# A new order for the jobs that fill the gaps of a delta-rule scan, with two score groups leaving PSUM through ScalarE

## The edit

The five attention groups are taken in the order 4, 0, 1, 2, 3. The score products of a group are issued in the order key half 0 map 0, key half 0 map 1, key half 1 map 0, key half 1 map 1 (a map has its own 64 rows of the operands). Masking and the minimum are a step of their own on VectorE (`se`); for the first two groups ScalarE first copies the scores out of PSUM. In `x6`/`t6` the eight products are issued first, then the eight transposes. The warm-up products ahead of `p5` are gone, as is the product of the first chunk with the zero state. ScalarE takes the eviction of `p6`. The values' SiLU is done for the first 768 columns head by head in the projection stage, for the rest in one go at chunk 4. The fillers of the scan have a new order.

```diff
@@ -52,6 +52,8 @@
 LAM0 = 0.8 - 0.6 * math.exp(-0.3 * 0)
 BLK = 32
 WARM = 12
+GROUPS = (H, 0, 1, 2, 3)
+TURN = {g: n for n, g in enumerate(GROUPS)}
 PAIRS = [(slice(64 * u, 64 * u + BLK), slice(64 * u + BLK, 64 * (u + 1))) for u in range(2)]
 ROW = 384
 GROUP = 4 * KD * P
...
@@ -181,12 +183,23 @@
         if 1 <= q <= H:
             s += [("kn", q - 1)]
         s += after.get(q, [])
-
-    def scores(g, m):
-        return [("sc", g, m, 0), ("sc", g, m, 1)]
-
-    def across(g):
-        return [("at", g, 0), ("at", g, 1)]
+        if q > H:
+            s += [("vs", q - 1 - H)]
+
+    def scores(n):
+        return [("sc", GROUPS[n], m, i) for i in range(2) for m in range(2)]
+
+    def leave(n):
+        return [("se", GROUPS[n], m, i) for i in range(2) for m in range(2)] + [("mx", GROUPS[n], 0), ("mx", GROUPS[n], 1)]
+
+    def across(n):
+        return [("at", GROUPS[n], 0), ("at", GROUPS[n], 1)]
+
+    def expd(n):
+        return [("ex", GROUPS[n], 0), ("ex", GROUPS[n], 1)]
+
+    def mixed(n):
+        return [("ca", GROUPS[n]), ("cb", GROUPS[n])]
 
     def turned(c):
         return [("vt", c), ("kt", c)]
...
@@ -194,29 +207,29 @@
     s += [("binit",)]
     for c in range(NB):
         s += [("R", c), ("kk", c)] + ([("xown",)] if c == 1 else [])
-    s += [("tin",)]
+    s += [("tin",), ("vs", H - 1)]
     s += [("vb", h, 0) for h in range(H)] + [("z", h) for h in range(H)]
-    s += [("qb", h) for h in range(H)] + [("kt", 0), ("kt", 1)]
-    s += [("solve", 0, BLK - 1), ("tout", 0, 4)] + scores(0, 0) + [("tout", 4, 6)] + scores(0, 1)
-    s += [("x5", 0), ("x5", 1), ("p5", 0), ("p5", 1)] + [("x6", 0), ("t6", 0), ("x6", 1), ("t6", 1), ("convb", 0), ("convb", 1), ("p6", 0), ("convb", 2), ("convb", 3)]
-    s += scores(1, 0) + [("mx", 0, 0), ("mx", 0, 1), ("vt", 0), ("ex", 0, 0), ("ex", 0, 1)]
-    fill = {(0, 0): ([("vt", 1), ("p6", 1)], [("ca", 0)]), (0, 1): (scores(1, 1) + [("x6", 2), ("t6", 2)], [("cb", 0)]),
-            (0, 2): ([("x6", 3), ("t6", 3)], [("mx", 1, 0), ("ex", 1, 0), ("qconv", 0)]),
-            (1, 0): (across(0), [("mx", 1, 1)]), (1, 1): ([("p6", 2)] + scores(2, 0), [("ex", 1, 1), ("qconv", 1)]),
-            (1, 2): (turned(2) + [("p6", 3)], [("ca", 1), ("cb", 1)]),
-            (2, 0): (scores(2, 1), [("mx", 2, 0), ("qconv", 2)]), (2, 1): (across(1), [("ex", 2, 0), ("mx", 2, 1)]),
-            (2, 2): (turned(3) + scores(3, 0), [("ex", 2, 1), ("qconv", 3), ("ca", 2)]),
-            (3, 0): (scores(3, 1), [("cb", 2), ("mx", 3, 0)]), (3, 1): (across(2), [("ex", 3, 0), ("mx", 3, 1), ("qconv", H)]),
-            (3, 2): (turned(4) + scores(4, 0), [("ex", 3, 1), ("ca", 3)]),
-            (4, 0): (scores(4, 1), [("cb", 3), ("mx", 4, 0)]), (4, 1): (across(3), [("ex", 4, 0), ("mx", 4, 1)]),
-            (4, 2): (turned(5) + [("l2q", 0), ("l2q", 1)], [("ex", 4, 1), ("ca", 4), ("sg_in",)]),
-            (5, 0): ([], [("cb", 4), ("qn",)]), (5, 1): (across(4) + [("av", 0)], []), (5, 2): (turned(6) + [("Rq", NB - 2), ("av", 1)], []),
-            (6, 0): ([("kq", 6), ("av", 2)], []), (6, 1): ([("av", 3), ("o", 6)], []), (6, 2): (turned(7) + [("Rq", NB - 1), ("sgk",), ("ha", 0), ("ha", 1)], [("an",)]),
-            (7, 0): ([("kq", 7), ("sgv",)], []), (7, 1): ([("woa", 0), ("woa", 1), ("o", 7)], [])}
+    s += [("qb", h) for h in range(H)] + [("kt", 0), ("kt", 1), ("vt", 0), ("vt", 1)]
+    s += [("solve", 0, BLK - 1), ("tout", 0, 6)] + scores(0) + [("x5", 0), ("x5", 1)] + scores(1)[0:2] + [("p5", 0), ("p5", 1)] + scores(1)[2:4]
+    s += [("x6", 0), ("t6", 0), ("x6", 1), ("t6", 1)] + leave(0) + expd(0) + [("convb", 0), ("p6", 0)]
+    s += leave(1) + [("convb", 1), ("p6", 1), ("convb", 2), ("convb", 3)]
+    fill = {(0, 1): ([("vt", 2), ("x6", 2), ("t6", 2)], []), (0, 2): ([("kt", 2)] + scores(2), expd(1) + mixed(0)),
+            (1, 0): (across(0), leave(2)), (1, 1): ([("vt", 3), ("p6", 2)], []), (1, 2): ([("kt", 3)] + scores(3), expd(2) + mixed(1) + [("qconv", 0)]),
+            (2, 0): (across(1), leave(3)), (2, 1): ([("vt", 4), ("x6", 3), ("t6", 3)], []),
+            (2, 2): ([("kt", 4)] + scores(4) + [("av", 0)], expd(3) + mixed(2) + [("qconv", 1)]),
+            (3, 0): (across(2), leave(4)), (3, 1): ([("vt", 5), ("p6", 3)], []),
+            (3, 2): ([("kt", 5), ("av", 1)], expd(4) + mixed(3) + [("qconv", 2)]),
+            (4, 0): (across(3), [("qconv", 3)]), (4, 1): ([("av", 2)], [("cs",), ("qconv", H)]),
+            (4, 2): ([("kt", 6)], mixed(4)),
+            (5, 0): ([("l2q", 0), ("l2q", 1)] + across(4), []), (5, 1): ([("vt", 6)], [("sg_in",), ("qn",)]),
+            (5, 2): ([("kt", 7), ("av", 3)], []),
+            (6, 0): ([("Rq", NB - 2), ("kq", 6)], []), (6, 1): ([("Rq", NB - 1), ("vt", 7)], []),
+            (6, 2): ([("o", 6), ("kq", 7), ("sgk",), ("ha", 0), ("ha", 1)], []),
+            (7, 0): ([("sgv",)], [("an",)]), (7, 1): ([("woa", 0), ("o", 7)], []), (7, 2): ([("woa", 1)], [])}
     for c in range(NB):
         for n, job in enumerate(("ks", "vn", "sa")):
             jobs, then = fill.get((c, n), ([], []))
-            s += [(job, c)] + jobs + then
+            s += ([(job, c)] if c or n else []) + jobs + then
     s += [("state_out",), ("woa", 2), ("woa", 3), ("hb", 0), ("hb", 1), ("gn",)]
     s += [("wo", n) for n in range(KD)]
     for layer in range(2):
...
@@ -728,8 +742,6 @@
                             mm = pe.matmul(b[lo, BLK * n:BLK * (n + 1)], low_all[hi, 16 * g + n, lo], inv_all[hi, 16 * g + n, hi], start=True, stop=True)
                 elif kind == "p5":
                     g = args[0]
-                    for n in range(WARM // 2):
-                        pe.matmul(b[:, 0:P], ones[:, :], ones[:, :], start=True, stop=True)
                     wait_evicted(pe, "x5", g)
                     pe.wait_ge(solved, 4)
                     for n in range(16):
...
@@ -743,10 +755,10 @@
                     assert JOB["t6", p] == J + 1
                     pe.wait_ge(evicted[(J + 1) % 8], (J + 1) // 8)
                     for n in range(8):
+                        last = pe.matmul(b[0:HALF, HALF * n:HALF * (n + 1)], low_all[HALF:P, 8 * p + n, 0:HALF], inv_all[HALF:P, 8 * p + n, HALF:P], start=True, stop=True)
+                    last.then_inc(job_full, 1)
+                    for n in range(8):
                         m = 8 * p + n
-                        last = pe.matmul(b[0:HALF, HALF * n:HALF * (n + 1)], low_all[HALF:P, m, 0:HALF], inv_all[HALF:P, m, HALF:P], start=True, stop=True)
-                        if n == 7:
-                            last.then_inc(job_full, 1)
                         mm = pe.transpose(b_of("t6", p)[0:HALF, HALF * n:HALF * (n + 1)], inv_all[0:HALF, m, 0:HALF], ident[0:HALF, 0:HALF])
                 elif kind == "p6":
                     p = args[0]
...
@@ -758,17 +770,19 @@
                     c = args[0]
                     src = kT if kind == "kt" else vT
                     if kind == "vt":
-                        pe.wait_ge(silu_done, 2 * H)
+                        pe.wait_ge(silu_done, 2 * H if (c + 1) * P <= CHUNKS[0][0] else 2 * H + 1)
                     for h in range(H):
                         mm = pe.transpose(b4(*st)[:, h, :], src[:, h, c * P:(c + 1) * P], ident[:, :])
                 elif kind == "ks":
                     c = args[0]
-                    if c:
-                        wait_evicted(pe, "sa", c - 1)
+                    wait_evicted(pe, "sa", c - 1)
                     mm = heads(st, lambda h: kT[:, h, c * P:(c + 1) * P], lambda h: state[:, h, :])
                 elif kind == "vn":
                     c = args[0]
-                    wait_evicted(pe, "ks", c)
+                    if c:
+                        wait_evicted(pe, "ks", c)
+                    else:
+                        wait_evicted(pe, "vt", c)
                     wait_evicted(pe, "p6", c // 2)
                     mm = heads(st, lambda h: inv[c][:, h, :], lambda h: v_beta[c % 2][:, h, :])
                 elif kind == "sa":
...
@@ -801,12 +815,12 @@
                             mm = pe.matmul(b[32 * h:32 * (h + 1), 0:n], qa[r, h, 0:32], kaT[r, h, 512 * i:512 * i + n], start=True, stop=True)
                 elif kind == "at":
                     g, i = args
-                    pe.wait_ge(a_done, g + 1)
+                    pe.wait_ge(a_done, TURN[g] + 1)
                     for n in range(4 * i, min(4 * i + 4, NB if g < H else L_HALO // P)):
-                        mm = pe.transpose(b4(*st)[:, n - 4 * i, :], prob[g % 2][:, 0, n * P:(n + 1) * P], ident[:, :])
+                        mm = pe.transpose(b4(*st)[:, n - 4 * i, :], prob[TURN[g] % 2][:, 0, n * P:(n + 1) * P], ident[:, :])
                 elif kind == "av":
                     h = args[0]
-                    for g in range(H + 1):
+                    for g in (h, H):
                         for i in range(2):
                             wait_evicted(pe, "at", g, i)
                     pe.wait_ge(halo_zero, 1)
...
@@ -1002,12 +1016,24 @@
```

(83 more changed lines are left out.)

## The computation

```python
# differential attention, 4 heads, 2 maps each, 64 wide
s = einsum('bqhmd,bkhmd->bhmqk', q, k) * DA ** -0.5 + bias   # then causal mask
p = softmax(s, axis=-1)
a = p[:, :, 0] - lam * p[:, :, 1]
out_a = einsum('bhqk,bkhe->bqhe', a, v)
# gated delta rule in chunks (WY form), 4 heads, 128 x 128 state
t_inv = triangular_solve(eye + L, eye)
v_new = t_inv @ v_beta - (t_inv @ (k_beta * exp(g))) @ S
o = q_dec @ S + attn @ v_new
S = S * exp(g_last) + k_dec.T @ v_new                        # one step per chunk
```

## Where the time went without the edit

| what | value |
|---|---|
| time, median of 3 runs | 821.4 us |
| time of the profiled execution | 818.81 us |
| its span on the slowest core | 817.0 us |
| spans of the 8 cores | 810.6 to 817.0 us |
| busy in the span: TensorE, VectorE, ScalarE | 754.1, 365.0, 237.6 us |
| TensorE busy in 300 to 450 us | 129.74 of 150.00 us |
| granted TensorE clock, mean over the span | 0.939 |
| granted clock in the 10 us stretches from 300 to 400 us | 0.67, 0.50, 0.84, 0.50, 0.93, 1.00, 0.66, 0.78, 0.71, 0.83 |
| the same from 400 to 430 us | 1.00, 1.00, 1.00 |

### Profiler output for the unedited kernel

The page is one execution under the profiler, slowest core; times in us unless marked ns, Lnnn a source line. Parts: engine busy times, 40 slices in busy tenths (PEclk is TensorE's granted clock), DMA queues, the critical chain, the costliest instruction groups (busy, mean ns, idle before and its releaser), DMA issues. The chain is left out here.

```text
span 817.0 us, 13369 instructions; the slowest of 8 cores (810.6 to 817.0 us)
## 1 busy us (share of the span) xinstructions
PE 754.1 (92%) x5596; PEld 714.5 (87%) x5596; DVE 365.0 (45%) x884; ACT 237.6 (29%) x533; POOL 109.2 (13%) x142
## 2 busy tenths in 40 slices
PE   4999999999999989987798999999998879999993
PEld 3899999988999975755798999999998879999993
DVE  2844317396558985384353212211159933212101
ACT  4641212257545225346341200000020352000001
POOL 1133412212201000000000034000008400000000
PEclk9999999999999966687998999999999899999997
DMA  8815250610003600002178994358996205865403
GB/s 272 277 54 176 76 150 7 208 49 31 1 1 104 192 20 15 1 1 103 33 237 291 311 354 186 143 187 291 336 325 233 90 1 207 301 221 206 149 1 26
DMA packets 15452, 119.85 MB, mean 147 GB/s; under 512 B 1772, under 2 KB 4080, under 8 KB 8608
## 3 DMA queue, kind: packets, MB, share of 16 engines
q1 hardware_dynamic: 13712, 107.46, 39.8%
q0 software_dynamic: 1680, 11.54, 4.5%
HBM read 117.23 MB, written 2.67 MB: 147 GB/s over the span
## 5 line engine op out<-in xcount | busy, mean ns | idle before, releaser
L571 PE MATMUL bank<-xn_room,big 128*128 128x160 f32 (+1 forms) x800 | 103.0, 288 | 0.0
L571 PEld LDWEIGHTS bank<-xn_room,big 128*128 128x128 f32 x800 | 101.1, 191 | 0.0
L1645 DVE TENSOR_TENSOR xn_room<-bank,xn_room 128x160 f32<-128x160 f32 (+1 forms) x44 | 13.6, 309 | 124.6 <-PE bank L571 113.4
L1733 POOL TENSOR_TENSOR wl<-ring,wh 128x1040 fp32r<-128x1040 f32 x17 | 45.2, 2669 | 128.8 <-ACT wh L918 128.7
L593 PE MATMUL bank<-xh,wh 128*128 128x384 f32 (+2 forms) x320 | 59.0, 327 | 0.0
L1185 ACT ACTIVATE xn_room<-xn_room 128x160 f32<-128x160 f32 (+1 forms) x44 | 14.3, 325 | 145.5 <-DVE xn_room L1645 145.5
L571 PE MATMUL bank<-xn_room,ring 128*128 128x160 f32 (+1 forms) x432 | 56.5, 288 | 0.0
L593 PE MATMUL bank<-xh,wl 128*128 128x384 f32 (+2 forms) x320 | 55.8, 317 | 0.0
L593 PE MATMUL bank<-xl,wh 128*128 128x384 f32 (+2 forms) x320 | 55.2, 315 | 0.0
L571 PEld LDWEIGHTS bank<-xn_room,ring 128*128 128x128 f32 x432 | 54.9, 191 | 0.0
L593 PEld LDWEIGHTS bank<-xh,wh 128*128 128x128 f32 x320 | 50.9, 191 | 3.9 <-issue 3.3
(11 more groups left out here) (384 smaller groups left out, 1313.6 us busy)
## 6 DMA issues: line engine op xcount, KB each, us to landing
big<-in_w_gu SPq DMA_DIRECT2D x13, 2048.0 KB, 14.1
ring<-in_w_in SPq DMA_DIRECT2D x28, 520.0 KB, 4.6
big<-in_w_dn SPq DMA_DIRECT2D x8, 1408.0 KB, 7.1
ring<-in_w_gu SPq DMA_DIRECT2D x5, 2048.0 KB, 11.7
gdn_room<-in_w_gu SPq DMA_DIRECT2D x4, 2048.0 KB, 10.2
ring<-in_w_dn SPq DMA_DIRECT2D x4, 1408.0 KB, 7.0
gdn_room<-in_w_dn SPq DMA_DIRECT2D x4, 1408.0 KB, 7.0
ring<-in_w_pw SPq DMA_DIRECT2D x2, 2048.0 KB, 10.7
```

The lines of the kernel that those rows point to most:

```text
L571: mm = pe.matmul(out[0][:, u * E:u * E + E - c0], w[:, 2 * (j % 2) + u, k, :], xf[:, k, c0:E], start=(k == 0), stop=(k == KD - 1))
L1645: dve.tensor_tensor(g, b[:, 0:E - c0], r, ALU.mult).then_inc(gate_scaled, 1)
L1733: pool.tensor_tensor(wl[:, s, :], w_raw[:, s, :], wh[:, s, :].bitcast(F32), ALU.subtract).then_inc(wl_done, 1)
```

## A guess before measuring

TensorE's order was taken to bound the kernel from block solve to last state update (428.06 us). Savings of 23 us plus the new order, partly given back in later chunks, put that update near 398 to 402: 795 us, range 781 to 812.

## Measured

New time over old: 0.9605, so faster.

The changed kernel takes 788.5 us (median of 8 runs, 787.36 to 789.96) against 821.1 us for the kernel before in the same measurement (median of 5 runs, 819.81 to 823.05): a ratio of 0.9605, 95% interval 0.9588 to 0.9621, so 32.6 us less. Three more runs of the kernel before took 840 to 844 us, and runs like these, in which the cores of a die went slower at a lower clock, are left out of the comparisons.

What follows compares the result with a forecast made beforehand.

Steps and rivals of the forecast that it cites:

- the 23 us that were forecast: Sum of TensorE work taken off its path: warm-up products, joins, overlapping score products and the dropped first state product.
- Joins: Block joins on TensorE: products ahead of transposes take 1.8 us, 1.6 us less each; 8 us at the clock granted.
- Maps' score products: Score products on TensorE: if row halves overlap, a group of four falls from 4 to 2 us, 8 us for four groups.
- Warm-up products: TensorE before the two second joins: removing the warm-up products saves 2.93 us each, 5.9 us.
- The rival that was forecast: Without warm-ups the clock stays low through the scan: chunks about 17 us, time 826 us; chance of slower 0.06.
- The dropped product with the zero state: First chunk's state product on TensorE: dropping it gives about 1.5 us.
- The first update: First state update, at the scan's start: should come near 311 us instead of 331.
- the earlier eviction of the inverses: Before the first update: the inverses' eviction no longer stands behind convolutions and scores; no size of its own given.
- The chunks: Seven chunks from first to last state update: 12.5 us each instead of 13.9, last update near 398 to 402 us.
- VectorE's mixing: Later chunks: mixing between state update and key-product eviction puts 2.5 to 4 us on the chain, giving part back.

## Afterwards

### Why the prediction was right, and which of its terms were not

The forecast was 795 us, 781 to 812; the kernel takes 788.5 us, from 821.1 us. The direction and the place were right: everything lies between the end of the block solve and the last state update, and the dense layers behind simply begin earlier. That the total came within 7 us is in part luck: the first update gained 5 us less than was forecast and the chunks 10 us more.

**The main cause.** Ahead of the first state update the gain is TensorE work that was saved. In the scan about half of it is saved work too, and the rest is that TensorE idles less and runs at the upper clock, as no step of the recurrence stands any longer behind a filler that waits. Three savings were undone in the new order: joins with products and transposes in turn, score products issued map by map, warm-up products back. Together that makes the stretch from the block solve to the output projection 138.9 us (130.5 to 140.9 us on the single cores), against 121.8 us after the change and 155.2 us before. So 17.1 us are these savings (one by one 11.5, 4.5 and 1.0 us), and 16.3 us are the rest of the change. The savings are 13.2 of the 14.6 us won ahead of the first update, and 4.4 of the 20.0 us won in the scan.

The other 15.6 us in the scan are not the order's waits alone. On one core, with the three savings undone, TensorE's idle time in the scan falls from 15.0 to 11.4 us, and its busy time from 82.9 to 70.1 us. Of those 12.8 us some 5.4 us are score products: 11.3 us of them stood in the scan before (four times 1.98 us for the heads and two times 1.71 us for the halo), three times 1.99 us stand there now, as the halo's are done ahead of the solve's end and both maps' stand side by side. That is saved work too, which no run undid; if all of it lay on the path, saved work is some 22 us of the 33.4, near the 23 us that were forecast for it, and the idle time and the clock are some 11 us (an estimate). The other 7.4 us or so of the busy time are taken to be the clock, which went from 0.84 to 0.95 in the scan. In the old order, joins with products and transposes apart and no warm-up products gave 9.1 us ahead of the first update and only 3.8 us in the scan, where the clock stayed at 0.87.

**Joins, forecast 8 us, measured 11.5 us.** Eight products and then eight transposes take 1.6 us at the upper clock where the mixed ones took 3.4 us (the forecast had 1.8 us), and 2.9 us at the lower clock in place of 5.1 us. With the mixed form back alone, 9.0 us of the first stretch and 2.5 us of the scan were lost: three of the four joins stood ahead of the first update, all three ran at the lower clock, and so did the products behind the third, into the scan.

**Maps' score products, forecast 8 us.** The two maps lie in different row halves of the array and do overlap: four products take 1.99 us, two of one map 1.98 us. On one core the score products between the block solve and the last update fell from 17.1 to 10.1 us of TensorE time, so the term was about right. The Trainium skill states the overlap in "TensorE: Matmul & The Clock Gate", section "Part 3: Packing small matmuls — row/col tiling": tiles at different row positions run at the same time, and it adds that matmuls start strictly in program order. The trace agrees with the first. For the second, with the products issued map by map a group would then need about three lengths of one 1 us product, since the second map's first one could not start ahead of the first map's second; it took 1.99 us, no more than in turn. Here the measurement decides. So the alternating order is worth nothing in itself where both maps stand side by side. Where it keeps each half group mixed (the pieces between the block joins) it saves 3.5 us, shown by issuing them map by map: 3.78 us a piece in place of 2.08. The run as a whole lost 4.5 us by it.

**Warm-up products, forecast 5.9 us, worth nothing.** This term failed. It took the 2.93 us of each pack as pure cost. Put back into the changed kernel, they left the time to the first update at 31.1 us (31.0 without) and the three stretches 1.0 us longer, within the spread of the cores: the clock of that stretch was 0.79 with them and 0.61 without, and a join's eight products behind them took 1.14 us in place of 1.96. The rival that was forecast (without warm-ups the clock stays low through the whole scan) was right for the stretch ahead of the first update, where it cancelled the gain, and wrong for the scan, where the clock rose. Its own sum comes to about 823 us rather than 826, as its last update at 430 us lies 2 us behind the measured 428.

**The dropped product with the zero state, forecast 1.5 us.** No run put it back. On one core it held TensorE for 1.7 us before, ahead of the first update, and with the three savings undone 1.4 us of the gain stay there, which fits.

**The first update, forecast 20 us earlier, came 14.6 us earlier.** The warm-ups gave nothing, as some 24 of the 31 us ran at 1.2 GHz ((1 - 0.61) / 0.5 of 31.0 us). And the earlier eviction of the inverses, from which the forecast hoped for more here, left no gain beyond the dropped product.

**The chunks, forecast 12.5 us each, took 11.1 us.** The forecast charged VectorE's mixing, now between a state update and the next key product's eviction, with 2.5 to 4 us per chunk. TensorE in fact waits at most 1.5 us there, since the transposes of the previous group run beside that eviction. And the forecast had no term for the clock in the scan, which rose from 0.84 to 0.96. That is the larger miss, and it lies on the gaining side: the order of the later chunks was priced as something that gives part of the gain back, and the scan won 20.0 us, of which 15.6 us (score products included) stayed with the three savings undone.

**What in the order does it.** With a group's mixing moved to just behind its own exponentials, and nothing else changed, the scan takes 100.5 us in place of 77.8. VectorE then waits up to 6.2 us for ScalarE with the scan's eviction behind it, TensorE idles 4.8 to 6.7 us, and comes back at the lower clock. The kernel before has two such waits of 4.7 and 3.5 us, and gaps of 5.2 and 3.9 us on TensorE. That this trait is enough to lose the scan's gain is shown. How the 15.6 us split among it, the halo's earlier scores, the heads' scores side by side, the evictions moved to ScalarE and the queries' SiLU with its two table loads moved out from between two exponentials was not tried apart.

### What to carry to other kernels

Where all engines walk one list in order, put ahead of a step of the recurrence only filler whose inputs were made a round earlier: one chunk of distance between exponentials and mixing was worth 22.7 us over four groups. Before counting warm-up products on TensorE as a cost, look at the granted clock behind it: 4.5 us of them, whose results nobody used, paid for themselves, as what followed ran at the upper clock. Work on different row halves must stand side by side to overlap, and operations of two kinds (product and transpose) belong in two runs, not in turn.

### What the runs showed of the hardware

- A 64x64 product followed by a 64x64 transpose costs 0.43 us a pair at the upper clock and 0.64 us at the lower; eight and eight in two runs cost 1.6 us at the upper clock (1.11 and 0.63, overlapping) and 2.9 us at the lower (1.96 and 1.06, overlapping).
- Two score products on one row half (64 rows, 512 columns, fp32) take 1.98 us, four on both halves 1.99 us, in either program order.
- In the scan the granted clock was at its lower level behind idle stretches of TensorE of 4 to 7 us, and the same four 128x128 products then took 2.04 to 2.08 us in place of 1.13 to 1.16. The Trainium skill has this drop to the half rate behind idle time in "TensorE: Matmul & The Clock Gate", section "HAM oscillation — how this bites in real kernels"; the trace agrees. It was not the only place: on core 0 of the kernel before the clock was also at 0.50 from 330 to 340 us with TensorE busy all the time, and from 362 to 366 us behind 1.8 us of idle time.
- Ahead of the first update the clock was at its lower level while TensorE ran the 32x32 and 64x64 products of the joins one after the other (mean 0.61 after the change, 0.56 with the mixed joins), and at its upper level from the end of the first six full-array warm-up products on, for some 14 us (mean 0.79).
